# Attention: the FFN weight casts move from the local to the selected part of a block, and queries and local keys are loaded one block earlier

## The chip, the cores and the metric

The kernel runs on the 8 cores of one Trainium2 chip. Each core computes one of the 8 sequences of the batch with the same program, and no core waits for another. The metric is the device time of the slowest core in microseconds (us). A profile records one execution; its span runs from the first to the last instruction of a core.

## The reference

One decoder layer on x of 4096 tokens by 1024 channels per core. The mixer normalises and modulates x, projects it, and splits the result between an attention group and a gated convolution. The attention has 8 query heads of 64 channels in 2 key groups, and sums three branches, each with its own keys, values and a gate: compressed keys (up to 255), selected blocks of keys, and a sliding window of 512. Then come an output projection with a gate on the residual, and a SwiGLU feed-forward layer (FFN, 2816 wide) with a short convolution. Cut to what matters here:

```python
o_c = softmax(q . kc - alibi, c_end <= t) @ vc             # compressed
idx = top_k(importance(p_c), 16)                           # from the compressed branch
o_s = softmax(q . k_sel - alibi, k <= t) @ v_sel           # selected
o_w = softmax(q . kw - alibi, 0 <= t - k < 512) @ vw       # local window
x = x + g1 * (concat(norm(gb0*o_c + gb1*o_s + gb2*o_w), norm(conv)) @ w_out)
x = x + g2 * ((silu(dwconv(h2 @ w_ffn_gate)) * (h2 @ w_ffn_up)) @ w_ffn_down)
```

## The kernel before

The program has three stages, one after the other: the projections (tiles `p_...`), the attention with its output projection (tiles `m_...`), and the FFN (tiles `f_...`). The projections write queries, selected keys, local keys and the convolution's result to scratch in DRAM (`q_scratch`, `ks_scratch`, `kw_scratch`, `mixc_scratch`).

The attention goes over 8 blocks of 512 queries (`tb`, `NTB` is 8). A unit is one branch of one head of one block: C (compressed), W (local), S (selected). `units()` gives the order: the 8 C units of block 0; then for each block its 8 W units (the local part), and then its 8 S units (the selected part), each followed by a C unit of the block after. So `("C", tb + 1, h)` needs the queries of block `tb + 1` while block `tb` is still at work. A unit's scores are matmuls into `m_slot`, ScalarE takes the exponential into `m_PT`, matmuls weight the values into one of 4 banks `m_sum`, and VectorE reads these out and so frees them. An S unit of block `tb` has 4 `tb` + 3 banks of scores, a W unit 5 (3 in block 0). Between the units stand fills: B brings the selection mask into `m_qS`, M transposes the finished attention, and X multiplies by `w_out` and needs `m_mixc`. They run in the W part and early S part of the block after.

Where the operands of a block lie:

- `qA[tb % 2]` holds queries of block `tb` for C and W: 64 rows from `q_scratch`, 4 rows of position terms. `load_qA` issues 2 DMAs (512 KB and 32 KB). One of the two buffers lies in `w_early`.
- `kwT` (in `w_early`) holds local keys of three blocks, slot `tb % 3`. `load_kw` issues 4 DMAs (two of 64 KB, two of 4 KB).
- `qS` holds the queries of the S units, one buffer, 512 KB, `ksT` the selected keys of all blocks (`load_ks`, 2 DMAs of 64 KB each).

The SyncE queue (SP) issues all of these in program order (L1095 to L1121). At the start it issues `ftab`, `qtab`, `load_ks(0)`, four quarters of `w_out` into `m_xr`, `qS`. Then there is one round for each block: it waits until the last S unit of the block before is weighted (L1103), issues `qS`, `load_ks(tb + 1)`, `load_kw(tb + 1)`, `load_qA(tb + 1)`, `ftab`, `mixc`, four tiles of x into `m_xr` (512 KB each, L1118), and last, as the X fills finish, four stores to `out` (L1121). Its DMAs for block `tb + 1` are thus issued as the W part of block `tb` begins. VectorE waits for `qtab` before its first work of the stage. GpSimd (POOL) scales the four quarters of `w_out` (L1037), each after its own load.

The FFN's weights are cast from float32 to bfloat16 by 22 DMAs from DRAM to DRAM that POOL issues (L1062, `w_ffn_scratch<-w_ffn`), one after the accumulation of certain units, until none is left:

```python
if kind == "W" and tb >= 1 and h % 2 == 0 or kind == "S" and tb in (1, 2, 3) and h % 2 == 0:
    c = next(casts, None)
    if c is not None:
        E.dma_start(out=wf_s[c], in_=wf_d[c]).then_inc(s_fc, 16)
```

That gives 4 casts in the W part and 4 in the S part of blocks 1 and 2, 4 in the W part of block 3 and 2 in its S part. The FFN loads the cast weights into SBUF at its start (L1342, 22 DMAs of 768 KB), behind a wait for all 22 casts, with the first tile of x1 ahead of them and the second behind them (L1337).

Of the kernel before, what the change touches and what calls it, by code (L numbers as in the profile page):

```python
# [12 lines left out]
S = 4096  # L13
# [6 lines left out]
NTB = S // TB  # L20
# [151 lines left out]
def build_program():  # L172
# [32 lines left out]
    with ExitStack() as st0:  # L205
# [10 lines left out]
        with ExitStack() as stW:  # L216
# [14 lines left out]
            with ExitStack() as st:  # L231
# [36 lines left out]
                s_pv, s_rv, s_pos, s_w2, s_caug, s_ov = [sem("p_" + n) for n in ("pv_in", "rv_in", "pos_in", "w2_in", "caug_in", "ov_in")]  # L268
# [485 lines left out]
            at = {k: i for i, k in enumerate(us)}  # L754
# [5 lines left out]
            pack_banks, unit_banks_end = [], {}  # L760
# [26 lines left out]
            with ExitStack() as st:  # L787
# [32 lines left out]
                s_score, s_exp, s_pv, s_fill, s_rel = [sem("m_" + n) for n in ("score", "exp", "pv", "fill", "sum_read")]  # L820
# [4 lines left out]
                with nc.Block() as block:  # L825
# [196 lines left out]
                    def _(E):  # L1022
# [10 lines left out]
                        for t, (w, i) in enumerate(ten):  # L1033
                            if t in wsteps:
                                kc = wsteps[t]
                                E.wait_ge(s_wst[kc], 16)
                                E.tensor_scalar(out=wout[:, kc, :], in0=xr[kc][:], scalar1=pv[:, PV_AOG + kc:PV_AOG + kc + 1], scalar2=None,  # L1037
                                                op0=ALU.mult).then_inc(s_wo, 1)
                            if w == "u":
                                kind, tb, h = us[i]  # L1040
                                E.wait_ge(s_rel, t + 1)
                                if kind == "C":
                                    g = h // 4
                                    if h % 4 == 0:
                                        E.wait_ge(s_ft[tb % 2], 16 * (tb // 2 + 1))
                                        E.tensor_tensor(out=imp[g][:, :, 1:64], in0=U[n_imp[t] % 2][:], in1=ftab[tb % 2][:, :, 1:64], op=ALU.add).then_inc(s_imp, 1)
                                    else:
                                        E.wait_ge(s_imp, n_imp[t])
                                        E.tensor_tensor(out=imp[g][:, :, 1:64], in0=U[n_imp[t] % 2][:], in1=imp[g][:, :, 1:64], op=ALU.add).then_inc(s_imp, 1)
                                else:  # L1050
                                    E.tensor_tensor(out=acc[tb % 2][:, :, h, :], in0=acc[tb % 2][:, :, h, :], in1=tmp[n_add[t] % 2][:], op=ALU.add).then_inc(s_add, 1)  # L1051
                                    if t in squares_at:
                                        tb, g = squares_at[t]
                                        a = acc[tb % 2][:, :, 4 * g:4 * g + 4, :]
                                        E.wait_ge(s_add, n_add[t] + 1)
                                        if 2 * tb + g > 0:
                                            E.wait_ge(s_red, 2 * tb + g)
                                        E.tensor_tensor(out=sqo[:], in0=a, in1=a, op=ALU.mult).then_inc(s_sqo, 1)
                                    if kind == "W" and tb >= 1 and h % 2 == 0 or kind == "S" and tb in (1, 2, 3) and h % 2 == 0:
                                        c = next(casts, None)  # L1060
                                        if c is not None:
                                            E.dma_start(out=wf_s[c], in_=wf_d[c]).then_inc(s_fc, 16)  # L1062
                            elif fills[i][0] == "X":
                                k = n_x[t]
                                ti = k // 2
                                E.wait_ge(s_rel, t + 1)
                                E.wait_ge(s_xr[ti % 4], 16 * (ti // 4 + 1))
                                o = xr[ti % 4][:, (k % 2) * 512:(k % 2) * 512 + 512]
                                E.tensor_tensor(out=o, in0=o, in1=tmpo[k % 2][:], op=ALU.add).then_inc(s_xadd, 1)  # L1069
                            for tb, g in later_red.get(t, []):  # L1070
                                E.wait_ge(s_red, 2 * tb + g + 1)
                                if 2 * tb + g > 0:
                                    E.wait_ge(s_out, 2 * tb + g)
                                E.tensor_scalar(out=rso[:], in0=ssq[:], scalar1=1.0 / 64, scalar2=EPS, op0=ALU.mult, op1=ALU.add).then_inc(*kp.up())
                                E.wait_ge(s_pool, kp.n)
                                E.tensor_tensor(out=rso[:], in0=rso[:], in1=mhalf[:], op=ALU.pow).then_inc(s_rso, 1)
# [3 lines left out]
                    @block.sync  # L1080
                    def _(E):
                        def load_qA(tb):
                            E.dma_start(out=qA[tb % 2][0:64, :, :], in_=q_v[:, :, tb * TB:(tb + 1) * TB]).then_inc(s_qa[tb % 2], 16)
                            E.dma_start(out=qA[tb % 2][64:68, :, :], in_=qaug_v[:, :, tb * TB:(tb + 1) * TB]).then_inc(s_qa[tb % 2], 16)

                        def load_kw(tb):
                            for g in range(2):
                                E.dma_start(out=kwT[0:64, tb % 3, g, :], in_=k_s[1][g * 64:(g + 1) * 64, tb * TB:(tb + 1) * TB]).then_inc(s_kw[tb % 3], 16)
                                E.dma_start(out=kwT[64:68, tb % 3, g, :], in_=kaug_s[:, tb * TB:(tb + 1) * TB]).then_inc(s_kw[tb % 3], 16)

                        def load_ks(tb):
                            for g in range(2):
                                E.dma_start(out=ksT[0:64, g, tb * TB:(tb + 1) * TB], in_=k_s[0][g * 64:(g + 1) * 64, tb * TB:(tb + 1) * TB]).then_inc(s_ks[tb % 2], 16)

                        E.dma_start(out=ftab[0][:], in_=ftab_d[0]).then_inc(s_ft[0], 16)  # L1095
                        E.dma_start(out=qtab[64:128, :], in_=qtab_d).then_inc(s_qtab, 16)
                        load_ks(0)
                        for kc in range(4):
                            E.dma_start(out=xr[kc][:], in_=wout_d[kc]).then_inc(s_wst[kc], 16)
                        for tb in range(NTB + 1):  # L1100
                            if tb < NTB:
                                if tb > 0:
                                    E.wait_ge(s_pv, unit_banks_end[at["S", tb - 1, 7]])  # L1103
                                E.dma_start(out=qS[0:64, :, :], in_=q_v[:, :, tb * TB:(tb + 1) * TB]).then_inc(s_qs, 16)
                            if tb + 1 < NTB:
                                load_ks(tb + 1)
                                load_kw(tb + 1)
                                load_qA(tb + 1)
                                E.dma_start(out=ftab[(tb + 1) % 2][:], in_=ftab_d[tb + 1]).then_inc(s_ft[(tb + 1) % 2], 16)
                            if tb > 0:  # L1110
                                v = tb - 1
                                E.dma_start(out=mixc[v % 2][:], in_=mixc_s[:, :, v * TB:(v + 1) * TB].rearrange("c p t -> p c t")).then_inc(s_mixc[v % 2], 16)
                                for ti in range(4 * v, 4 * v + 4):
                                    if ti < 4:
                                        E.wait_ge(s_wo, ti + 1)
                                    else:
                                        E.wait_ge(s_st[ti % 4], 16 * (ti // 4))
                                    E.dma_start(out=xr[ti % 4][:], in_=x_t[ti]).then_inc(s_xr[ti % 4], 16)  # L1118
                                for ti in range(4 * v, 4 * v + 4):
                                    E.wait_ge(s_xadd, 2 * ti + 2)  # L1120
                                    E.dma_start(out=out_t[ti], in_=xr[ti % 4][:]).then_inc(s_st[ti % 4], 16)  # L1121
                        for i in range(4):
                            E.wait_ge(s_st[i], 16 * NTB)
# [342 lines left out]
```

## Time and profile before

| What | Value |
|---|---|
| Median of 3 timed runs | 2562.05 us (2553.83 to 2566.2) |
| The profiled execution's own time | 2575.26 us |
| Its span (core 2, the slowest) | 2572.6 us |
| Spans of the 8 cores | 2517.3 to 2572.6 us |
| TensorE matmul busy, core 2 | 2183.4 us, 85% of the span |
| ScalarE, VectorE, GpSimd busy | 49%, 47%, 28% |
| Start of the attention's first load, core 2 | 529.64 us |
| Start of the FFN's first load, core 2 | 1501.70 us |

The time of a run is that of its slowest core, so a gain counts only as far as it shortens the slowest one. The profiled execution is longer than all three timed runs, by 13.2 us against their median.

### The profile page before, as it was taken

To read this page: it belongs to the slowest core of one execution; us is meant where nothing else is said; L and a number is where in the kernel's file an instruction comes from. 1 tells how busy PE (TensorE), PEld (TensorE's weight loads), DVE (VectorE), ACT (ScalarE), POOL (GpSimd) and SP (SyncE) were. 2 spreads that over 40 slices of the span, in tenths; PEclk is the share of its full clock that TensorE was granted. 3 is DMA by queue.
4 is the path that set the end of the run, shared out by engine and by line. 5 is a ranking of instruction groups with operands and counts; after the bars stand their busy time and mean duration, and the time that the engine had idled before them with its cause. 6 is when DMAs were issued, how large, how long until landed. Compare 5 with 4: busy or idle time off the path is not lost. (4 is left out here: it accounts for less than half of the span.)

```text
span 2572.6 us, 55068 instructions; the slowest of 8 cores (2517.3 to 2572.6 us)
## 1 busy us (share of the span) xinstructions
PE 2183.4 (85%) x18611; PEld 1405.1 (55%) x18611; DVE 1206.9 (47%) x2833; ACT 1257.0 (49%) x1942; POOL 718.2 (28%) x617
## 2 busy tenths in 40 slices
PE   6878878867867988888888656999999999999998
PEld 1434434445545555555555434666666666666665
DVE  0455656457635444424331123555555555555554
ACT  1444535436657788888888712232323333232322
POOL 4256353034533323222221221111111111111111
PEclk8999989968989999999999977999999999999999
DMA  9823425346868321202010163000000000000000
GB/s 243 177 92 93 134 90 130 71 96 105 124 124 128 78 82 36 64 26 74 18 59 18 58 234 118 34 34 34 34 34 34 34 34 34 34 34 34 34 18 34
DMA packets 65116, 190.71 MB, mean 74 GB/s; under 512 B 10856, under 2 KB 36912, under 8 KB 61952
## 3 DMA queue, kind: packets, MB, share of 16 engines
q1 hardware_dynamic: 56688, 157.34, 19.2%
q0 software_dynamic: 8160, 29.86, 9.0%
q8 instruction: 161, 2.64, 0.4%
q14 instruction: 107, 0.88, 0.1%
HBM read 172.99 MB, written 61.64 MB: 91 GB/s over the span
## 5 line engine op out<-in xcount | busy, mean ns | idle before, releaser
L947 ACT ACTIVATE m_PT<-m_slot 128x1024 bf16<-128x1024 f32 (+2 forms) x768 | 722.4, 976 | 210.9 <-PE m_sum L887 68.5
L1245 ACT ACTIVATE f_A<-f_ring,pv 128x256 f32<-128x256 f32 x352 | 166.8, 474 | 714.6 <-PE f_ring L1209 714.6
L1213 PE MATMUL f_ring<-f_hT,f_wf 128*128 128x256 bf16 x2816 | 369.1, 273 | 50.5 <-DVE f_act L1286 43.8
L1209 PE MATMUL f_ring<-f_hT,f_wf 128*128 128x258 bf16 x2816 | 373.8, 274 | 21.9 <-DVE f_act L1286 17.2
L1277 DVE SCALAR_TENSOR_TENSOR f_t<-f_ring,pv,f_A 128x256 f32<-128x256 f32 x352 | 170.1, 483 | 469.4 <-ACT f_A L1245 469.4
L856 PE MATMUL m_slot<-m_qS,m_ksT 128*128 128x512 bf16 (+3 forms) x1152 | 334.9, 366 | 56.6 <-ACT m_PT L947 43.1
L1194 PE MATMUL f_down<-f_wf,f_act 128*128 128x512 bf16 x1408 | 357.0, 380 | 0.0
L887 PEld LDWEIGHTS m_sum<-w_V,m_PT 128*128 128x128 bf16 x5424 | 261.0, 99 | 155.7 <-issue 42.6
L1209 PEld LDWEIGHTS f_ring<-f_hT,f_wf 128*128 128x128 bf16 x2816 | 271.9, 98 | 132.7 <-issue 41.0
L1213 PEld LDWEIGHTS f_ring<-f_hT,f_wf 128*128 128x128 bf16 x2816 | 270.0, 98 | 104.7 <-issue 67.3
L887 PE MATMUL m_sum<-w_V,m_PT 128*128 128x65 bf16 x5424 | 292.8, 196 | 34.7 <-DVE m_tmp L993 20.0
L1316 POOL TENSOR_TENSOR f_x1t<-f_x1t,f_tmpd 128x512 f32<-128x512 f32 x64 | 79.9, 1271 | 815.2 <-DVE f_tmpd L1268 815.2
L1051 POOL TENSOR_TENSOR m_acc<-m_acc,m_tmp 128x256 f32<-128x256 f32 x128 | 92.9, 726 | 368.5 <-DVE m_tmp L993 368.1
L1194 PEld LDWEIGHTS f_down<-f_wf,f_act 128*128 128x128 bf16 x1408 | 137.0, 97 | 100.9 <-issue 1.7
L1279 DVE SCALAR_TENSOR_TENSOR f_t<-f_ring,pv,f_t 128x256 f32<-128x256 f32 x352 | 170.3, 484 | 37.1 <-DVE f_t L1277 0.5
L430 PE MATMUL p_big<-p_hT,p_wc 128*128 128x512 bf16 x768 | 180.9, 386 | 0.0
L1286 DVE TENSOR_TENSOR f_act<-f_ring,f_t 128x256 bf16<-128x256 f32 x352 | 146.1, 415 | 1.2 <-ACT f_t L1248 0.4
L1248 ACT ACTIVATE f_t<-f_t 128x256 f32<-128x256 f32 x352 | 143.0, 406 | 1.6 <-DVE f_t L1279 1.6
L696 POOL TENSOR_SCALAR p_xn<-w_early,p_rst 128x1024 bf16<-128x1024 f32 x32 | 93.5, 2938 | 175.6 <-ACT p_rst L491 175.6
L987 DVE RECIPROCAL m_rw<-m_sum 128x4 f32<-128x4 f32 x128 | 22.9, 179 | 252.8 <-PE m_sum L887 252.4
L1069 POOL TENSOR_TENSOR m_xr<-m_xr,m_tmpo 128x512 f32<-128x512 f32 x64 | 81.2, 1268 | 205.6 <-DVE m_tmpo L1009 205.0
L856 PEld LDWEIGHTS m_slot<-m_qS,m_ksT 128*128 128x128 bf16 x1152 | 83.9, 98 | 95.9 <-issue 79.4
(181 smaller groups left out, 2739.0 us busy)
## 6 DMA issues: line engine op xcount, KB each, us to landing
p_wr<-w_ada SPq DMA_DIRECT2D x8, 2304.0 KB, 12.3
w_ffn_scratch<-w_ffn POOLq DMA_DIRECT2D x22, 768.0 KB, 13.2
f_wf<-w_ffn_scratch SPq DMA_DIRECT2D x22, 768.0 KB, 25.4
w_early<-x SPq DMA_DIRECT2D x32, 512.0 KB, 11.6
m_xr<-x SPq DMA_DIRECT2D x32, 512.0 KB, 10.3
out<-m_xr SPq DMA_DIRECT2D x32, 512.0 KB, 2.8
f_x1t<-out SPq DMA_DIRECT2D x16, 1024.0 KB, 5.0
out<-f_x1t SPq DMA_DIRECT2D x16, 1024.0 KB, 4.0
```

Of the source, the lines that this page charges most:

```text
L430: m = E.matmul(out=out, lhsT=w[:, kc, c0:c0 + 128], rhs=h[:, kc, :], start=(kc == 0), stop=(kc == 7))
L856: m = E.matmul(out=o, lhsT=ksT[:, g, kt * 128:(kt + 1) * 128], rhs=qS[:, h, c0:c1], start=(i == 0), stop=not dg, skip_group_check=True)
L887: m = E.matmul(out=sm[:, s * 128:s * 128 + 65], lhsT=lt, rhs=V[:, kt, 0 if kind == "S" else 1, g, :], start=st_, stop=sp, skip_group_check ...
L947: E.activation(out=PT[p % 3][:, 0:n], in_=slot[p % len(SLOTB)][:, 0:n], func=AF.Exp).then_inc(s_exp, 1)
L1194: m = E.matmul(out=down[i][:], lhsT=act[k % NA][:, (i // 2) * 128:(i // 2 + 1) * 128], rhs=wd(c, i % 2), start=(c == 0), stop=(c == NFF - 1))
L1209: m = E.matmul(out=b[:, 0:TBF + 2], lhsT=wg(c, kc), rhs=hT[:, kc, :], start=(kc == 0), stop=(kc == 7))
L1213: m = E.matmul(out=b[:, 0:TBF], lhsT=wu(c, kc), rhs=hT[:, kc, 2:TBF + 2], start=(kc == 0), stop=(kc == 7))
L1245: E.activation(out=A0[k % 3][:], in_=ring[place["G", fb, c] % 4][:, 0:TBF], func=AF.Identity, scale=fw(0, c)).then_inc(s_A, 1)
L1248: E.activation(out=tt[(k - 1) % 3][:], in_=tt[(k - 1) % 3][:], func=AF.Silu).then_inc(s_silu, 1)
L1277: E.scalar_tensor_tensor(out=tt[k % 3][:], in0=G[:, 1:TBF + 1], scalar=fw(1, c), in1=A0[k % 3][:], op0=ALU.mult, op1=ALU.add).then_inc(s_t ...
L1279: E.scalar_tensor_tensor(out=tt[k % 3][:], in0=G[:, 2:TBF + 2], scalar=fw(2, c), in1=tt[k % 3][:], op0=ALU.mult, op1=ALU.add).then_inc(s_t ...
L1286: E.tensor_tensor(out=act[(k - 1) % NA][:], in0=ring[place["U", fp, cp] % 4][:, 0:TBF], in1=tt[(k - 1) % 3][:], op=ALU.mult).then_inc(s_ac ...
```

## The change

The casts are issued only in S parts, 4 per block from block 1 on: blocks 1 to 5 get 4, block 6 gets the last 2. The loads of `qA` and `kwT` for block 1 go to the head of the SP queue. Those for block `tb + 2` are issued in round `tb` behind the tiles of x, after a new wait for the last W unit of block `tb` (which is the last reader of the slots they overwrite), and ahead of the stores. Nothing else changes: the program of TensorE, VectorE and ScalarE in this stage is the same.

```diff
-if kind == "W" and tb >= 1 and h % 2 == 0 or kind == "S" and tb in (1, 2, 3) and h % 2 == 0:
+if kind == "S" and tb >= 1 and h % 2 == 0:
     c = next(casts, None)
...
+load_kw(1)
+load_qA(1)
 E.dma_start(out=ftab[0][:], in_=ftab_d[0]).then_inc(s_ft[0], 16)
 E.dma_start(out=qtab[64:128, :], in_=qtab_d).then_inc(s_qtab, 16)
 load_ks(0)
...
     if tb + 1 < NTB:
         load_ks(tb + 1)
-        load_kw(tb + 1)
-        load_qA(tb + 1)
         E.dma_start(out=ftab[(tb + 1) % 2][:], in_=ftab_d[tb + 1]).then_inc(s_ft[(tb + 1) % 2], 16)
...
             E.dma_start(out=xr[ti % 4][:], in_=x_t[ti]).then_inc(s_xr[ti % 4], 16)
+    if tb + 2 < NTB:
+        E.wait_ge(s_pv, unit_banks_end[at["W", tb, 7]])
+        load_kw(tb + 2)
+        load_qA(tb + 2)
+    if tb > 0:
         for ti in range(4 * v, 4 * v + 4):
             E.wait_ge(s_xadd, 2 * ti + 2)
             E.dma_start(out=out_t[ti], in_=xr[ti % 4][:]).then_inc(s_st[ti % 4], 16)
```

The SP queue at the start of the attention, before (`w_early<-kw_scratch` and `<-kaug_scratch` are the local keys, `m_qA` the queries of block 1):

```order
L1095 DMA m_ftab<-ftab 128x256
L1096 DMA m_qtab<-qtab 64x512
L1093 DMA m_ksT<-ks_scratch 64x512 x2
L1099 DMA m_xr<-w_out 128x1024 x4
L1104 DMA m_qS<-q_scratch 64x8x512
```

and now (the two rows of local keys stand there twice, once for each key group):

```order
L1088 DMA w_early<-kw_scratch 64x512
L1089 DMA w_early<-kaug_scratch 4x512
...
L1083 DMA m_qA<-q_scratch 64x8x512
L1084 DMA m_qA<-qaug_scratch 4x8x512
L1097 DMA m_ftab<-ftab 128x256
L1098 DMA m_qtab<-qtab 64x512
L1093 DMA m_ksT<-ks_scratch 64x512 x2
L1101 DMA m_xr<-w_out 128x1024 x4
L1106 DMA m_qS<-q_scratch 64x8x512
```

Six DMAs now stand ahead of `ftab`, `qtab` and the quarters of `w_out`. The round of block 2 on SP, before (again without the second pair of local keys; the loads are those of block 3):

```order
L1104 DMA m_qS<-q_scratch 64x8x512
L1093 DMA m_ksT<-ks_scratch 64x512 x2
L1088 DMA w_early<-kw_scratch 64x512
...
L1083 DMA m_qA<-q_scratch 64x8x512
L1084 DMA m_qA<-qaug_scratch 4x8x512
L1109 DMA m_ftab<-ftab 128x256
L1112 DMA m_mixc<-mixc_scratch 128x4x512
L1118 DMA m_xr<-x 128x1024 x4
L1121 DMA out<-m_xr 128x1024 x4
```

and now (the loads of keys and queries are those of block 4; those of block 3 are in the round of block 1):

```order
L1106 DMA m_qS<-q_scratch 64x8x512
L1093 DMA m_ksT<-ks_scratch 64x512 x2
L1109 DMA m_ftab<-ftab 128x256
L1112 DMA m_mixc<-mixc_scratch 128x4x512
L1118 DMA m_xr<-x 128x1024 x4
L1088 DMA w_early<-kw_scratch 64x512
...
L1083 DMA m_qA<-q_scratch 64x8x512
L1084 DMA m_qA<-qaug_scratch 4x8x512
L1126 DMA out<-m_xr 128x1024 x4
```

The queries and local keys have moved behind `mixc` and the tiles of x, and they now serve the block after next. On POOL, the W part of block 1 and the first S unit, before:

```order
L1051 TENSOR_TENSOR m_acc<-m_acc,m_tmp 128x4x64
L1062 DMA w_ffn_scratch<-w_ffn 32x12288
L1074 TENSOR_SCALAR m_rso<-m_ssq 128x16
L1076 TENSOR_TENSOR m_rso<-m_rso,mhalf 128x16
L1051 TENSOR_TENSOR m_acc<-m_acc,m_tmp 128x4x64 x2
L1062 DMA w_ffn_scratch<-w_ffn 32x12288
L1051 TENSOR_TENSOR m_acc<-m_acc,m_tmp 128x4x64 x2
```

and now:

```order
L1051 TENSOR_TENSOR m_acc<-m_acc,m_tmp 128x4x64
L1074 TENSOR_SCALAR m_rso<-m_ssq 128x16
L1076 TENSOR_TENSOR m_rso<-m_rso,mhalf 128x16
L1051 TENSOR_TENSOR m_acc<-m_acc,m_tmp 128x4x64 x8
L1062 DMA w_ffn_scratch<-w_ffn 32x12288
L1046 TENSOR_TENSOR m_imp<-m_U,m_ftab 128x4x63
```

The four casts between the accumulations of the W units are gone; the first cast of the block now follows the accumulation of its first S unit.

## Rows read from the trace of the kernel before

**Rows 1.** The spans of the cores: core, span, mean granted TensorE clock.
```profile
core 0: 2517.3 us, clock 0.965
core 2: 2572.6 us, clock 0.953
```

**Rows 2.** Windows, core 2, blocks 1-4: length; PE, PEld, DVE, ACT, POOL busy; clock; DMA share; GB/s.
```profile
602.60:685.10 82.50, 66.73 (x728) 43.06 (x726) 55.18 (x150) 50.63 (x53) 42.17 (x48) 0.93 0.87 142
685.10:790.90 105.80, 79.86 (x888) 51.67 (x888) 52.67 (x145) 65.98 (x69) 41.69 (x47) 0.87 0.71 120
790.90:906.50 115.60, 95.58 (x1080) 60.98 (x1080) 52.92 (x145) 85.02 (x92) 39.93 (x44) 0.94 0.56 104
906.50:1024.30 117.80, 103.94 (x1248) 66.78 (x1248) 53.54 (x145) 101.30 (x109) 37.13 (x38) 1.00 0.18 55
```

**Rows 3.** Windows, core 0, its blocks 1 to 3.
```profile
589.30:668.90 79.60, 66.12 (x719) 42.91 (x726) 55.02 (x150) 50.36 (x53) 42.00 (x48) 0.91 0.83 147
668.90:756.90 88.00, 74.40 (x877) 48.31 (x888) 51.88 (x145) 65.74 (x69) 41.59 (x47) 0.98 0.78 144
756.90:861.00 104.10, 88.97 (x1065) 58.45 (x1080) 52.62 (x144) 84.86 (x92) 39.89 (x44) 1.00 0.53 116
```

**Rows 4.** Timeline, TensorE of core 2: start, length, work, [idle before, releaser].
```profile
731.92 0.59 PE L849 MATMUL m_slot<-m_qA,w_kcT 68*128 68x512 bf16 x1 [14.31 <-DMA m_qA<-qaug_scratch]
810.90 0.23 PE L865 MATMUL m_slot<-w_Lfar,ident_bf 128*128 128x128 bf16 x1 [3.25 <-issue]
824.84 0.35 PE L887 MATMUL m_sum<-w_V,m_PT 128*128 128x65 bf16 x6 [3.88 <-issue]
837.72 1.01 PE L915 MATMUL m_sum<-m_wout,m_mixa 128*128 128x512 bf16 x2 [4.04 <-DMA m_mixc<-mixc_scratch]
```

**Rows 5.** Waits, TensorE of cores 1, 3, 4, 7, 685 to 860: total, times, longest.
```profile
PE m_slot L849 <- DMA m_qA<-qaug_scratch: 14.0, 1, 14.0
PE m_slot L849 <- DMA m_qA<-qaug_scratch: 14.8, 1, 14.8
PE m_sum L915 <- DMA m_mixc<-mixc_scratch: 14.1, 1, 14.1
PE m_slot L849 <- DMA m_qA<-qaug_scratch: 12.3, 1, 12.3
```

**Rows 6.** Timeline, SP queue of core 2, in the rounds of blocks 2 and 4.
```profile
685.11 6.85 SPq L1104 DMA_DIRECT2D m_qS<-q_scratch  x1
692.01 10.22 SPq L1093 DMA_DIRECT2D m_ksT<-ks_scratch  x2
709.35 0.82 SPq L1084 DMA_DIRECT2D m_qA<-qaug_scratch  x1
...
908.44 0.60 SPq L1088 DMA_DIRECT2D w_early<-kw_scratch  x1
911.26 0.67 SPq L1084 DMA_DIRECT2D m_qA<-qaug_scratch  x1
```

**Rows 7.** The line of the casts, core 2: issue time min/median/max, first and last.
```profile
L1062 POOL DMA_DIRECT2D w_ffn_scratch<-w_ffn x22: 532/532/645, 609.9 to 859.2; - x22
DMA to landing us min/median/max: 6.7/13.2/23.3
```

**Rows 8.** Timeline, core 2, start of the attention: VectorE and GpSimd.
```profile
537.53 0.16 DVE L975 TENSOR_SCALAR m_rw<-m_sum 128x4 f32<-128x4 f32 x1 [8.19 <-DMA m_qtab<-qtab]
546.85 2.85 POOL L1037 TENSOR_SCALAR m_wout<-m_xr,pv 128x1024 bf16<-128x1024 f32 x1 [2.37 <-DMA m_xr<-w_out]
```

**Rows 9.** Start of the FFN, cores 2 and 0: SP's first issue, then the windows.
```profile
1501.70 0.39 SPq L1337 DMA_DIRECT2D f_x1t<-out  x1
1501.70:1560.00 58.30, 18.07 (x128) 13.46 (x128) 8.81 (x22) 7.06 (x14) 6.69 (x5) 0.65 0.95 318
1455.67 0.39 SPq L1337 DMA_DIRECT2D f_x1t<-out  x1
1455.70:1503.70 48.00, 17.91 (x127) 13.36 (x128) 8.80 (x22) 7.06 (x14) 6.66 (x5) 0.68 0.99 385
```

## The prediction

> **What bounds the kernel now.** I read the spans of the cores first, because a run is as long as its slowest core. Core 2 needs 2572.6 us and core 0 only 2517.3 us for the same program [rows 1], so 55 us lie in waits that one core has and another has not. The next view is the windows, one for each block of the attention, cut where SP issues the `qS` of a round. The reader is to compare two cores line by line. Blocks 1, 2 and 3 take core 2 82.5, 105.8 and 115.6 us [rows 2] and core 0 79.6, 88.0 and 104.1 us [rows 3], although ScalarE is busy for the same 50, 66 and 85 us on both. The same lines show why: the 16 DMA engines are busy 0.56 to 0.87 of these stretches, against 0.18 in block 4, where the casts are over.
>
> The timeline of TensorE names the waits. In block 2 of core 2 it stands still for 14.31 us, until the queries of block 3 are in `m_qA`; in block 3 it waits 3.25 and 3.88 us for nothing that the profile shows ("issue") and 4.04 us for `m_mixc` [rows 4]. The list of waits of cores 1, 3, 4 and 7 shows one of 12.3 to 14.8 us each, three for `m_qA` and one for `m_mixc` [rows 5]. The SP queue tells where it comes from: in the round of block 2 the `qS` DMA alone took 6.85 us to issue, the two of `ksT` 10.22 us, and the last one of `m_qA` went out at 709.35, 24 us after the round began; in block 4 the six loads of local keys and queries took from 908.44 to 911.93, 3.5 us in all [rows 6]. The casts, 22 of them between 609.9 and 859.2 us, each land 6.7 to 23.3 us after their issue [rows 7] and fill the engines exactly when a round is being loaded. These waits lie on the path: TensorE feeds ScalarE, and both stand still together. From block 4 on ScalarE's exponentials (101.3 of 117.8 us) and TensorE (103.9) fill the time [rows 2].
>
> **The change part by part.** I work the sum on core 2 of the profiled execution, span 2572.6 us, own time 2575.26 us.
>
> Loads one block ahead and casts out of the W part, together, since both act on the same waits. The queries of block 3 are now issued at the end of W of block 1, most of a block before they are used, so 14.31 us have no cause left. `mixc` and the tiles of x move up past six DMAs, and the W part, in which the round's loads travel, has no cast of its own block in it. What a block costs without these waits I take from core 0, the nearest row, where the same casts and loads were in flight but none of the long waits fell: 17.8 us less in block 2, 11.5 us in block 3, 2.9 us in block 1, in all -32.2 us. The low end of the gain is the waits by themselves, 14.31 + 4.04 + 3.25 + 3.88 = 25.5 us. The high end goes beyond core 0: block 4 without casts takes 117.8 us at 101.3 us of ScalarE, and by the difference of ScalarE's work block 3 would take 101.4 us and block 2 82.3 us, another 8.4 us, in all 40.6 us. I stay with core 0, since half of the casts remain in these blocks.
>
> The head of the SP queue. Six DMAs now stand ahead of `qtab` and of the quarters of `w_out`. VectorE's first work already waits 8.19 us for `qtab`, and POOL 2.37 us for its first quarter [rows 8], so nothing covers a delay here: VectorE then works off eight C units and TensorE waits for its banks. The price is between 0, if the transfers overlap and VectorE catches up, and 5.7 us: 3.5 us to issue six such DMAs [rows 6] and 2.2 us for 680 KB at the 318 GB/s of the weight load [rows 9]. I take +4 us, near the upper end, as the issue alone is 3.5 us.
>
> Casts in blocks 4 to 6. Ten of them move into blocks that had none. A cast's issue takes POOL 0.532 us [rows 7], so 5.3 us if every one lay on the path; POOL is busy for 37 of 118 us in block 4 [rows 2], so most is covered. Taken: +1 us, with ends 0 and 5.3.
>
> The new wait on SP. Behind the wait for the last W unit stand six loads and the four stores of the block before, and behind those the next round. The stores need the X fills, which end in the S part, after that unit in any case, and the next round waits for the end of the S part. I cost it at nothing; if the cover were gone, the stores would go out at most 3.5 us later, with most of an S part to spare.
>
> The weight load at the start of the FFN. From SP's first issue to the end core 2 takes 1070.9 us (2572.6 - 1501.70), core 0 1061.6 us (2517.3 - 1455.67): core 0 comes 46 us earlier and loads at 385 GB/s, core 2 at 318 [rows 1, 9]. After the change the cores lie closer together, so the load may slow for those that had it to themselves; core 2 already has the slow one. I take 0, with ends +9.3 (one more such step) and -9.3.
> The Trainium skill (HBM Reference, Specifications (TRN2)) states that two cores share a memory domain, with about 425 GB/s for a core that streams alone and about 358 for each of two. As an estimate by that page, the 22 loads of 768 KB would take 41 us alone and 48 us beside a neighbour, and a core that loses its solitude would end 8 us later than by the sum here; the trace has both its rates below the page's.
>
> Sum: -32.2 + 4 + 1 + 0 = -27.2 us, which is 2548.1 us for the profiled execution. That execution is 13.2 us above the median of the three timed runs. If these have the waits in full, the median becomes 2562.05 - 27.2 = 2534.9 us; if the 13.2 us are themselves part of the waits, only 14.0 us of gain remain and it becomes 2548.1 us. I take the point between, rounded: **2540 us**.
>
> **The rivals.**
> (1) The gain is mostly one execution's luck. Core 0 shows that the same program can run without the long waits, so the timed runs may have had smaller ones; against this, five of eight cores have one [rows 4, 5], and the slowest of eight nearly always will. With half of the 14.0 us left the time is 2555 us.
> (2) The weight load takes back what the attention gives, as cores reach it together. For it: 385 against 318 GB/s [rows 9]. Against it: core 2 is already at the lower rate. Price 9.3 us on top of the forecast, 2549 us.
> The rule of the Trainium skill's HBM Reference above speaks for this one, with 8 us for 9.3 us.
> (3) Slower: the casts strike in the S parts. In block 3, TensorE twice stopped 3.25 and 3.88 us at "issue" while casts were in flight [rows 4], 3.6 us in the mean; blocks with casts at half density might show such a stop for each cast. All 22 would cost 79 us against a gain of 27, so 2562 - 27 + 79 = 2614 us; it decides from 1.2 us for each cast on. Against it: block 2 of core 0 has eight casts and is only 5.7 us longer than by ScalarE's work [rows 3].
> (4) The gain goes past core 0's blocks, by the 8.4 us worked out above: 2532 us.
> That the change does not do what it says can be left out: the order of the queues shows the loads and casts where the words put them.
>
> **How the numbers follow.** About 0.5% (12.8 us) is what a measurement of this kernel can tell from no change, so the bounds are 2549 and 2575 us. The forecast, waits gone and the start 4 us later, has 0.60; rival (1) 0.13; (2) 0.10; (3) 0.06; (4) 0.11. Faster gets the forecast, (4) and 0.04 of (2), whose time lies on the bound: 0.75. The same gets (1) and the rest of (2): 0.19. Slower is (3): 0.06. The range reaches down to 2520 us, the high end of the gain with a start that costs nothing (2562 - 40.6 = 2521), and up to 2557 us, which takes in (2) and most of (1); it leaves out (3) and about 0.1 of the tails.
>
> **What would show it.** Right: no wait of TensorE for `m_qA` or `m_mixc` above 2 us on any core; block 2 of the slowest core at 82 to 90 us and block 3 at 101 to 106 us; the DMA share of blocks 1 to 3 down and of blocks 4 and 5 up; the cores' spans within some 30 us instead of 55; VectorE's wait for `qtab` 11 to 14 us instead of 8.19, and block 0 longer by about 4 us. Wrong: block 2 still above 95 us, "issue" waits of TensorE in the S parts of blocks 4 to 6, or an FFN of more than 1080 us on the slowest core.

## The result, and the profile after

The changed kernel takes 2547.8 us in the median, the kernel before on the same chip 2559.6 us; the comparison gives a ratio of 0.9941 with a 95% interval of [0.9915, 0.9966]. Executions in which the cores of a die show a lower granted clock, and which take some per cent longer, are left out of all times and ratios here. The profiled execution stands at the median (own time 2547.79 us, longest span 2545.4 us), whereas the one of before stood 13.2 us above that of its timed runs.

The spans of all cores now lie within 22 us, and the slowest core is another one, core 5 instead of core 2 (compare [rows 1]):
```profile
core 0: 2523.5 us, clock 0.963
core 2: 2529.1 us, clock 0.960
core 5: 2545.4 us, clock 0.956
```
The windows of core 5, blocks 1 to 4, in the columns of [rows 2]: length, five engines, clock, DMA share, GB/s.
```profile
616.48:693.90 77.42, 66.05 (x728) 42.93 (x727) 55.19 (x150) 50.95 (x53) 40.13 (x44) 0.93 0.43 109
693.90:782.36 88.46, 79.18 (x888) 51.37 (x888) 52.38 (x145) 66.34 (x69) 39.75 (x43) 0.92 0.44 109
782.36:883.77 101.41, 90.53 (x1080) 58.29 (x1080) 53.55 (x144) 84.80 (x92) 38.99 (x42) 1.00 0.42 98
883.77:1002.31 118.54, 103.53 (x1248) 66.67 (x1248) 53.67 (x144) 100.89 (x109) 39.07 (x42) 1.00 0.34 85
```
ScalarE's work is what it was, and the blocks that took core 2 82.5, 105.8 and 115.6 us take 77.4, 88.5 and 101.4 us. The last column but one has changed with them: the DMA engines are busy 0.42 to 0.44 of these blocks instead of 0.56 to 0.87, and 0.34 of block 4 instead of 0.18. Block 3 is 101.4 or 101.6 us on every core, the time that the prediction worked out for it from the difference of ScalarE's work. No core has a wait of TensorE for `m_qA` or `m_mixc` in these blocks any more; of the "issue" stops, two are longer than 1 us (3.0 us on core 2, 2.5 us on core 4).

The casts account for the share. Their line on core 5: issue time min/median/max, first and last, and the time to landing, [rows 7].
```profile
L1062 POOL DMA_DIRECT2D w_ffn_scratch<-w_ffn x22: 529/570/645, 647.5 to 1209.2; - x22
...
DMA to landing us min/median/max: 6.4/7.2/10.3
```
They land after 7.2 us in the median where it was 13.2, and the longest took 10.3 instead of 23.3.

The start of the attention answers to [rows 8], and here the change loses. VectorE, GpSimd and the SP queue of core 5:
```profile
553.97 0.16 DVE L975 TENSOR_SCALAR m_rw<-m_sum 128x4 f32<-128x4 f32 x1 [21.95 <-DMA m_qtab<-qtab]
...
555.57 0.66 POOL L1046 TENSOR_TENSOR m_imp<-m_U,m_ftab 128x252 f32<-128x252 f32 x1 [19.97 <-DVE m_acc L984]
...
532.32 0.45 SPq L1088 DMA_DIRECT2D w_early<-kw_scratch  x1
...
536.83 0.67 SPq L1098 DMA_DIRECT2D m_qtab<-qtab  x1
```
VectorE waits 21.95 us for `qtab` instead of 8.19; the eight cores wait 17.9 to 23.5 us. Only 4.5 us of the new wait is issue (532.32 to 536.83): the transfer itself lands 17 us after that. The old one was hardly a wait for `qtab`: on cores 0, 1, 5, 6 and 7 of the kernel before VectorE stands still for 7.6 to 8.1 us at this place until TensorE has filled the first `m_sum` (7.62 us on core 0). TensorE stands behind VectorE for 12.76 us, until its banks are read:
```profile
555.50 0.59 PE L884 MATMUL m_sum<-w_vcx,m_PT 128*128 128x128 bf16 x4 [12.76 <-DVE m_acc L984]
```
Block 0, from SP's first issue of the attention to the `qS` of the next round, takes 80.1 to 85.7 us on the eight cores where it took 70.0 to 74.5.

The step from core 2 of before to core 5 of after, the slowest core of each, piece by piece in us:

| piece | before, core 2 | after, core 5 | difference |
|---|---|---|---|
| up to SP's first issue of the attention | 529.6 | 532.3 | +2.7 |
| block 0 | 73.0 | 84.2 | +11.2 |
| blocks 1 to 3 | 303.8 | 267.3 | -36.5 |
| blocks 4 to 7 | 595.2 | 594.6 | -0.6 |
| FFN | 1070.9 | 1067.0 | -3.9 |
| span | 2572.6 | 2545.4 | -27.2 |

### The profile page after: what moved, and what is told of

Same layout as the page of the kernel before. It is cut to its first block and busy times, and to the rows that moved or that the text cites. A ratio compares the mean times of both kernels' runs of the same rounds, so it can differ in the third digit from the quotient of the medians.

```text
span 2545.4 us, 55074 instructions; the slowest of 8 cores (2523.5 to 2545.4 us)
## 1 busy us (share of the span) xinstructions
PE 2174.2 (85%) x18611; PEld 1402.6 (55%) x18611; DVE 1204.2 (47%) x2833; ACT 1257.5 (49%) x1942; POOL 717.5 (28%) x617
```

## The experiments

The time is the median; the ratio is to the kernel before, on the same chip. The experiments ran on three chips, on which the kernel before takes 2553.4 to 2561.1 us in the median, so rows of different chips are compared by their ratios. Blocks are those of the profiled execution, over its eight cores, in us.

| kernel | us | ratio, 95% interval | block 0 | blocks 1 to 3 |
|---|---|---|---|---|
| the change | 2547.8 | 0.9941 [0.9915, 0.9966] | 80.1-85.7 | 262.4-268.3 |
| e2 casts only | 2535.0 | 0.9903 [0.9879, 0.9926] | 70.1-73.9 | 262.4-265.2 |
| e3 loads only | 2564.1 | 1.0017 [0.9999, 1.0035] | 80.7-83.9 | 273.4-287.3 |
| e9 loads ahead, head as before | 2554.8 | 0.9978 [0.9955, 1.0001] | 70.2-73.8 | 267.3-294.7 |
| e4 head only | 2570.5 | 1.0036 [1.0013, 1.0059] | 80.5-86.1 | 269.6-314.7 |
| e1 the change, head back | 2532.3 | 0.9896 [0.9872, 0.9921] | 69.9-74.3 | 262.8-267.6 |
| e5 tables ahead of the six loads | 2540.1 | 0.9938 [0.9916, 0.9960] | 75.2-79.3 | |
| e6 POOL's loads held back | 2535.4 | 0.9925 [0.9901, 0.9949] | 71.6-72.8 | |
| e7 head back, POOL's loads held | 2534.7 | 0.9917 [0.9891, 0.9942] | 69.9-70.1 | |
| e8 head back, second x tile first | 2505.0 | 0.9803 [0.9777, 0.9828] | | |
| e10 e7 with the second x tile first | 2502.9 | 0.9783 [0.9753, 0.9812] | 69.8-70.0 | |

### Which part carries the gain

e2 takes the kernel before and changes only the rule of the casts:
```
-if kind == "W" and tb >= 1 and h % 2 == 0 or kind == "S" and tb in (1, 2, 3) and h % 2 == 0:
+if kind == "S" and tb >= 1 and h % 2 == 0:
```


> The kernel before with the rule of the casts alone changed; all loads as before. Theory A (the casts in the W part are what delays the round's loads): no wait for queries or mixc above 2 us on any core, blocks 1 to 3 at 262 to 270 us on all cores, block 0 at 70 to 74 us, time 2535 to 2540 us, that is faster than the whole change. Rival C (the early loads are what removes the waits): waits of 5 us or more for the queries of block 3 stay on some cores and the time is within 5 us of the kernel before.

It gives the whole gain by itself. The SP queue of its core 2, in the round of block 2, stands against [rows 6]:
```profile
677.14 5.32 SPq L1104 DMA_DIRECT2D m_qS<-q_scratch  x1
682.51 1.79 SPq L1093 DMA_DIRECT2D m_ksT<-ks_scratch  x2
...
687.17 0.68 SPq L1084 DMA_DIRECT2D m_qA<-qaug_scratch  x1
```
The loads stand where they stood before, but the last of `m_qA` goes out 10 us after the round began instead of 24, mostly since `ksT` takes 1.79 us instead of 10.22. On no core does TensorE wait for a transfer in blocks 1 to 3, and its longest "issue" stop is 1.1 us. The casts in the W part were the cause, and the order of the loads was not.

What made the casts harmful there is not separated. On core 2 of the kernel before, those of block 2's W part go out at 690.95, 701.27, 707.85 and 712.26 us, while the round that began at 685.11 is being loaded, but also only 4 to 10 us apart, closer than the 13.2 us that a cast takes to land. On core 5 of the change those of block 2's S part go out 16 to 18 us apart. No run leaves casts in the W part and spaces them wider, so the place and the spacing remain two explanations.

e3 has the change's loads and the casts of before. e9 does the same with block 1's six loads left where they were, so that only the move of the later blocks' loads is tried:
```
                                 load_ks(tb + 1)
-                                load_kw(tb + 1)
-                                load_qA(tb + 1)
+                                if tb == 0:
+                                    load_kw(1)
+                                    load_qA(1)
...
+                            if tb + 2 < NTB:
+                                E.wait_ge(s_pv, unit_banks_end[at["W", tb, 7]])
+                                load_kw(tb + 2)
+                                load_qA(tb + 2)
+                            if tb > 0:
```


> The kernel before with the loads of the change (block 1's at the head, the others two blocks ahead), and the casts where they were. Theory A: the wait for the queries of block 3 is gone, but waits at issue and for mixc stay, blocks 1 to 3 at 270 to 290 us, block 0 at 80 to 86 us, so the time is that of the kernel before or above it, 2555 to 2570 us. Rival C: blocks 1 to 3 as short as with the whole change, time 2545 to 2550 us.

> The kernel before with queries and local keys loaded two blocks ahead at the end of the W part, block 1's loads at their old place, and the casts where they were. It is what the early loads are worth by themselves without the price of the head. Theory A (the casts in the W part are the cause, early loads move only one of the round's loads out of their way): block 0 at 70 to 75 us, blocks 1 to 3 at 273 to 287 us as with the early loads and the head, time 2550 to 2558 us. Rival C (the early loads are worth as much as the casts): 2533 to 2540 us.

Without the cast rule the loads give some 0.2%, with an interval from 0.9955 to 1.0001 that takes in no change; with the head in it the ratio is 1.0017. The waits of TensorE from block 1 on, cut to the two that matter, in e9 on core 4 and in e3 on core 0 (total, times, longest):
```profile
PE m_sum L915 <- DMA m_mixc<-mixc_scratch: 16.2, 1, 16.2
PE m_sum L887 <- issue: 6.7, 2, 3.4
```
```profile
PE m_slot L856 <- issue: 8.0, 10, 3.1
PE m_sum L887 <- issue: 4.6, 5, 1.6
```
The wait for `m_qA` is gone in both, as it must be when the queries come a block earlier, but TensorE then waits for the next transfer in line, `m_mixc` (13.9 to 16.2 us on three cores of e9), or shows "issue" stops, whose reason the profile does not show. Blocks 1 to 3 of e9 spread from 267.3 to 294.7 us over the cores, wider than the expectation had it.

### What the head of the queue costs

e4 is the kernel before with block 1's six loads at the head of SP's queue:
```
+                        load_kw(1)
+                        load_qA(1)
                         E.dma_start(out=ftab[0][:], in_=ftab_d[0]).then_inc(s_ft[0], 16)
...
                                 load_ks(tb + 1)
-                                load_kw(tb + 1)
-                                load_qA(tb + 1)
+                                if tb > 0:
+                                    load_kw(tb + 1)
+                                    load_qA(tb + 1)
```
e1 is the change with these six back behind `load_ks(1)`:
```
-                        load_kw(1)
-                        load_qA(1)
                         E.dma_start(out=ftab[0][:], in_=ftab_d[0]).then_inc(s_ft[0], 16)
...
                                 load_ks(tb + 1)
+                                if tb == 0:
+                                    load_kw(1)
+                                    load_qA(1)
```


> The kernel before, in which only the six loads of block 1 move to the head of the SP queue. Theory A: VectorE's wait for qtab 18 to 23 us, block 0 at 80 to 86 us, time 8 to 13 us above the kernel before: about 2570 us. Rival B: within 3 us of the kernel before.

> The changed kernel, except that the loads of queries and local keys of block 1 stand where they stood before (behind qS and the selected keys of block 1, ahead of the second ftab), so the head of the SP queue is that of the kernel before. Theory A (the six loads at the head cost 10 to 14 us, because VectorE's wait for qtab grew from 8 to 18 to 23 us): VectorE's wait for qtab returns to 7 to 10 us, block 0 (from SP's first issue to the qS of block 1) from 80 to 86 us back to 70 to 74 us, blocks 1 to 3 stay at 262 to 269 us, and the time is 8 to 13 us below the changed kernel: about 2537 us. Rival B (the start is bound by the bytes that have to come anyway, and the slowest cores are slow for another reason): the wait for qtab shrinks, but another wait of block 0 takes its place and the time stays within 3 us of the changed kernel.

Three pairs differ by the head alone: the change against e1 (0.9941 and 0.9896), e3 against e9 (1.0017 and 0.9978), and e4 against 1. They give 0.45, 0.39 and 0.36%, or 9 to 12 us of 2560 us; each is little more than its uncertainty, but all three agree, and block 0 shows the loss on every core. e4 shows the early loads without help from the casts' rule: block 0 takes 80.5 to 86.1 us, and the waits stay, 35.1 us in two for `m_mixc` on core 3. In e1 block 0 is back at 69.9 to 74.3 us, and the kernel stands level with e2: between 0.9896 and 0.9903 the loads two blocks ahead show no gain.

Why 8.2 us became some 20 had two explanations: the order in SP's queue, or the transfers of GpSimd's queue (`kone` and the second half of `w_out`), which run at the same time. e5 puts both tables ahead of the six loads:
```
-                        load_kw(1)
-                        load_qA(1)
                         E.dma_start(out=ftab[0][:], in_=ftab_d[0]).then_inc(s_ft[0], 16)
                         E.dma_start(out=qtab[64:128, :], in_=qtab_d).then_inc(s_qtab, 16)
+                        load_kw(1)
+                        load_qA(1)
```
e6 leaves the six loads ahead and lets GpSimd wait for `qtab` before it issues its own:
```
+                        E.wait_ge(s_qtab, 16)
+                        for g in range(2):
+                            E.dma_start(out=ksT[64:128, g, :], in_=kone_d).then_inc(s_kone, 16)
                         E.dma_start(out=wout[:, 4:8, :], in_=wout_d[4:8].rearrange("k p n -> p k n")).then_inc(s_woc, 16)
```


> The changed kernel with ftab and qtab ahead of the six loads of block 1; selected keys, the quarters of w_out and qS still behind them. Theory A1 (only qtab matters at the head): VectorE's wait for qtab back to 7 to 10 us, block 0 at 70 to 74 us and the time that of the kernel with the whole head as before, 2531 to 2535 us. Rival A2 (the quarters of w_out, which POOL scales in between the C units, are late by the same 10 us and hold POOL, and VectorE's selection behind it): the wait for qtab is back, but VectorE waits 5 us or more for POOL in block 0 and block 0 takes 75 to 80 us; time 2537 to 2545 us.

> The changed kernel, in which POOL issues its two loads at the start of the stage (the constant half of the selected keys, and the lower half of w_out, 2 MB in float32) only after qtab has landed. Theory D (the six loads are slow because SP's queue shares the engines with POOL's queue at the head, so 680 KB go at half of some 150 to 200 GB/s): VectorE's wait for qtab falls from 18 to 23 us to 9 to 13 us, block 0 to 73 to 78 us, time about 2540 us. Rival E (the six loads are slow by themselves, by their rows of 1 KB and the four-row pieces): the wait stays at 16 us or more and the time within 3 us of the changed kernel.

In e5 VectorE's first wait falls to 7.6 to 8.4 us, on four cores again ended by TensorE, yet block 0 keeps about half of its loss. The six loads now delay the quarters of `w_out`; GpSimd waits for them and VectorE for GpSimd. Core 4 of e5:
```profile
552.81 2.85 POOL L1037 TENSOR_SCALAR m_wout<-m_xr,pv 128x1024 bf16<-128x1024 f32 x1 [8.80 <-DMA m_xr<-w_out]
...
556.40 0.42 DVE L982 TENSOR_TENSOR m_U<-m_sum,m_rw 128x252 f32<-128x252 f32 x1 [4.66 <-POOL m_imp L1046]
...
566.78 0.23 DVE L956 MAX8 m_m<-m_imp 128x8 f32<-128x64 f32 x1 [4.39 <-POOL m_imp L1049]
```
In e6 the queue of SP is in the change's order, and still `qtab` lands 4.9 us after its issue on core 4, against 17.0 us on core 5 of the change. The DMA view of the two, for the start of the attention (the change first): the queues with packets, MB and share of the engines, then the issue with its time to landing.
```profile
q0 software_dynamic: 688, 2.10, 58.0%
q1 hardware_dynamic: 1248, 1.58, 30.8%
...
m_qtab<-qtab SPq DMA_DIRECT2D x1, 128.0 KB, 17.0
```
```profile
q1 hardware_dynamic: 1139, 1.17, 64.5%
...
m_qtab<-qtab SPq DMA_DIRECT2D x1, 128.0 KB, 4.9
```
q0 is GpSimd's queue, q1 SP's. Beside GpSimd's queue SP's moves 1.58 MB in 22 us, 72 GB/s; without it 1.17 MB in 9.4 us, 124 GB/s. VectorE waits 9.2 to 10.6 us in e6 and block 0 takes 71.6 to 72.8 us, as before the change. So it took both, the six loads ahead of `qtab` and a second queue at work on the same engines, to make the wait 14 us longer: with either out of the way (e1, e6) block 0 is back. In the time, e5 and e6 cannot be told from the change, as the intervals overlap; the reading rests on the traces. The Trainium skill (DMA: Bandwidth & Descriptors, Queues, rings and completion order) states that an engine takes turns between its queues, a whole packet at a time. The trace fits that as far as it goes: both queues move packets in the same stretch, and the one with the larger packets (2.10 MB in 688, against 1.58 MB in 1248) holds the larger share; the order in which the packets took turns is not shown.

e7 joins e1 and the held loads of e6.

> The kernel with casts in the S part and loads ahead, block 1's loads back at their old place, and in addition POOL's two loads held until qtab has landed. Theory D: the wait for qtab falls from 8 us to 4 to 6 us and block 0 by 2 to 4 us, time 2528 to 2531 us. Rival E: no change of the wait, time 2531 to 2535 us.

Block 0 becomes 69.9 to 70.1 us on every core, and VectorE no longer waits for `qtab`, but its first wait is as good as unchanged. Core 1:
```profile
539.25 0.16 DVE L975 TENSOR_SCALAR m_rw<-m_sum 128x4 f32<-128x4 f32 x1 [7.61 <-PE m_sum L884]
```
It is 7.6 to 7.8 us on every core and TensorE ends it, so a wait of 4 to 6 us, as expected, was not to be had. What block 0 gains is another stop: in e1 VectorE waits 3.0 to 4.4 us for GpSimd's `m_imp` on cores 0, 3, 5 and 7, and in e7 it does not. The time does not follow: 2532.9 to 2535.0 us, and an interval that overlaps e1's. In the profiled executions the slowest core of e7 (core 7) is 2.7 us ahead of that of e1 (core 5) in block 0 and 6.6 us behind in blocks 1 to 3; why is open. That expectation missed.

### A stop that none of this touches

At the start of the FFN of every kernel so far ScalarE stands still for the second tile of x, which is queued on SP behind the 22 loads of the weights. Core 5 of the change, SP and ScalarE:
```profile
1478.88 33.74 SPq L1347 DMA_DIRECT2D f_wf<-w_ffn_scratch  x22
1512.67 7.02 SPq L1342 DMA_DIRECT2D f_x1t<-out  x2
...
1537.44 1.06 ACT L1241 ACTIVATE f_junk<-f_x1t 128x1024 bf16<-128x1024 f32 x1 [25.94 <-DMA f_x1t<-out]
```
e8 is e1 with that load first, and e10 adds the same to e7:
```
                     load(0)
+                    load(1)
                     for c in range(NFF):
...
-                    load(1)
```


> The kernel with casts in the S part and loads ahead, block 1's loads back at their old place, and in the FFN the second tile of x1 loaded ahead of the 22 weight loads. Theory F (at the start of the FFN, ScalarE stops some 25 us for the second tile, which stands behind all weights, and TensorE with it, so it is the place in the queue and not the bandwidth that costs): ScalarE's long wait is gone, the FFN takes 1040 to 1052 us instead of 1064 to 1068, time 2512 to 2520 us. Rival G (TensorE would wait for the weights themselves just as long): the FFN shrinks by less than 5 us, time 2528 to 2535 us.

> All that the earlier runs point to: casts in the S part, loads ahead with block 1's at their old place, POOL's two loads held until qtab has landed, and the second tile of x1 ahead of the weights. If the hold is worth what block 0 shows (2 to 4 us on the cores that waited for qtab), the time is 2501 to 2504 us, below the 2506 us without the hold; if the slowest core is set by when its attention starts, 2504 to 2508 us.

e8 takes 2505.0 us, beyond its expectation: the FFN goes from 1064.5-1068.5 us to 1037.9-1041.2 us, some 27 us, so the stop, 25.1 to 27.0 us on the cores of e1, lay on the path in full and nothing else took its place. SP's queue on core 3 of e8:
```profile
1462.69 0.90 SPq L1343 DMA_DIRECT2D f_x1t<-out  x2
1463.69 35.95 SPq L1349 DMA_DIRECT2D f_wf<-w_ffn_scratch  x22
```
e10 is the fastest, 2502.9 us, 1.6% or some 40 us below the change by the ratios. Its interval overlaps that of e8, so what GpSimd's held loads add there is not shown.

## Why the prediction held, and where it did not

The time of 2547.8 us lies inside the range and on the side that was forecast, 7.8 us above the point. The total of the sum, -27.2 us on the profiled execution, came out to the tenth, and that is luck: the head cost 7.2 us more than its term and the last core began the attention 2.7 us later, which is in no term, while the waits gave 4.3 us more, the FFN 3.9 and the casts 1.6.

**The waits of blocks 1 to 3** went as argued: they came from the casts, and they went with them. The 55 us between cores 2 and 0 were not all waits, as the prediction opens: 11.0 us are a later start of the attention, 9.3 the FFN and 32.0 blocks 1 to 3, but the term took only these last. The term was -32.2 us and the profiled executions show -36.5 us. The bound of 40.6 us fits block 3, which comes out at its 101.4 us; block 2 misses it by 6 us on core 5. So rival (4) was half right, and keeping to core 0 "since half of the casts remain" was too careful by 4 us. The prediction credited loads and casts together; e2 and e9 separate them, and the casts carry all of it.

The low end of that term, the waits by themselves, left out what follows a stop. After the 14.31 us of [rows 4] the granted clock on core 2 is 0.50 (1.2 GHz) from 731.9 to 736.0 us, though TensorE is busy throughout, and 1.00 (2.4 GHz) from 737 to 745 us. In block 3, which had three stops, the same 1080 matmuls take 95.58 us at a mean clock of 0.94 before [rows 2] and 90.53 us at 1.00 after, so TensorE works 5 us less in a block that is 14 us shorter. Block 2 of core 5 still has a clock of 0.92; on core 0, at 1.00, it takes 85.7 us instead of 88.5.

**The head of the SP queue** is the term that was mis-sized: +4 us with a bound of 5.7, measured +11.2 on the slowest core and 9 to 12 us by three pairs of kernels. The step that failed is the price of the 680 KB "at the 318 GB/s of the weight load". SP's queue has 95.1% of the engines' time during the weight load of core 5, in packets of some 5 KB. The rows to take were those of the stretch itself, first core 2 of the kernel before, then core 5 of the change:
```profile
529.60:533.60 4.00, 3.57 (x8) 1.02 (x8) 0.00 (x0) 1.71 (x2) 2.85 (x7) 0.50 0.74 128
533.60:537.60 4.00, 3.05 (x14) 1.69 (x15) 0.07 (x1) 2.53 (x3) 0.00 (x0) 0.50 1.05 182
532.30:554.00 21.70, 9.08 (x38) 4.02 (x38) 0.03 (x1) 6.29 (x6) 2.85 (x7) 0.58 0.90 170
```
The engines were nearly full there before the change, at 128 to 182 GB/s. At the 72 GB/s that SP's queue got beside GpSimd's, 680 KB need 9.4 us instead of 2.2. The second half of the mistake was to look at SP's queue alone, when GpSimd's transfers run beside it; e6 shows that without them the loss is gone. The wait for `qtab` was foreseen at 11 to 14 us and is 17.9 to 23.5. That nothing covers a delay there was right, but the 8.19 us were TensorE's time to the first `m_sum` as much as the transfer's.

**The casts in blocks 4 to 6**, taken at +1, cost nothing that can be seen: blocks 4 to 6 are 117.7, 134.1 and 150.0 us on nearly every core, with ten casts in them or without. Rival (3), an "issue" stop for every cast, falls with that: 22 casts per core ran in S parts, and two stops above 1 us remain on eight cores. Of the wait added on SP nothing is seen either: TensorE waits for no transfer that is queued behind it.

**The FFN**, taken at 0, is -3.9 us from the slowest core of before to that of after. The cores that were early before pay: core 0 goes from 1061.6 to 1065.2 us, core 5 from 1061.0 to 1067.0 and core 6 from 1061.5 to 1067.9; no core is above 1068.5. That is rival (2) at 3.6 to 6.4 us of its 9.3, and core 5 is the one that now ends last in the profiled execution. The 8 us that the prediction estimated from the Trainium skill (HBM Reference, Specifications (TRN2)) for a core that loses its solitude are above all three; which cores share a memory domain is not shown here.

**The point.** The prediction stood between 2534.9 us and 2548.1 us, depending on whether the 13.2 us by which the profiled execution exceeded the median were part of the waits. The runs speak for that: without the waits the five executions of e2 lie within 4.6 us, those of the kernel before on the same chip within 22.0, and e2 gains 25 us on the median where blocks 1 to 3 of the profiled execution had 36.5 us to lose. The timed runs of before were not traced, so it is not shown. With the head at 4 us instead of 9 to 12 the change would, as an estimate from these numbers, have come out at 2540 to 2543 us. A profiled execution above its median promises more than the median can give.

## What to carry to other kernels

When a load arrives late, look first at what else the DMA engines carry in that stretch: here moving and spreading a background transfer out of the loading phase was worth everything, and issuing the load a block earlier nothing measurable. A DMA put at the head of a queue has a price where all queues are full; take its rate from that very stretch, with the share that the other queues hold. And compare the slowest core before and after by pieces, since a total that agrees can hide a loss that is worth undoing.

## What had not been expected of the hardware

A transfer of 128 KB landed 4.9 us after its issue with GpSimd's queue silent, and 17.0 us after it with that queue holding 58% of the engines' time. A tile queued behind 22 weight loads stopped ScalarE for 26 us; moving it ahead of them shortened the FFN by some 27 us, and the issue of the loads took 36 us (core 3 of e8) where it had taken 34 (core 5 of the change). And a stop of 14.31 us of TensorE was followed by 4 us of work at a granted clock of 0.50.
